# A hybrid diffusion trunk on one core: the first pairs of modulation weights are loaded, summed and turned into columns in another order

### What does this kernel compute?

```python
def adaln(cond, w, b):
    return (jax.nn.silu(cond) @ w + b).reshape(cond.shape[0], N_MOD, D_MODEL)

def modulate(x, g, shift, scale):
    return rms_norm(x, g) * (1 + scale) + shift

    x = x + 0.5 * m[:, 2] * swiglu(modulate(x, norm_g[0], m[:, 0], m[:, 1]), ffn_in[0], ffn_out[0])
```

### What does the change do?

Six edits, all in the opening. SP issues pair 3 ahead of unit 1. The copy of the sums moves from DVE to ACT, where it stands between the norms of the blocks. The columns are made by two transposes of the whole 128 rows, and DVE adds the four partial sums with a reduction of 128 x 4 from PSUM before it makes shift and scale. PE's order from sums 2 on is written out: tiles of unit 1 come later, and a tile of block k-1 now stands between sums k and columns k. 14 matmuls of constants are put at four places (6, 4, 2 and 2). ACT's split of unit 1 stands after the norm of block 2, DVE's after `low(0, 3)`.

```diff
                     load_pair(0)
                     load_unit(u0)
-                    load_pair(1)
-                    load_pair(2)
+                    for k in range(1, 4):
+                        load_pair(k)
                     load_unit(u0 + 1)
-                    for k in range(3, KT):
+                    for k in range(4, KT):
                         load_pair(k)
...
+                if n == 0:
+                    part_copy(0)
                 act.wait_ge(stat_done, n + 1)
...
+            def part_copy(k):
+                act.wait_ge(mod_used, k + 1)
+                if k >= 2:
+                    act.wait_ge(cols_done, k - 1)
+                nc.scalar.activation(mod_part[:, k % 2, :], ps[:, SUM_BANK[k % 2], 0:PAIR], ACT.Copy).then_inc(part_copied, 1)
...
             split(0)
-            norm(0, 0, 2)
-            split(1)
-            norm(0, 2, KT)
+            for d in range(KT):
+                norm(0, d, d + 1)
+                if d == 2:
+                    split(1)
+                if d + 1 < KT:
+                    part_copy(d + 1)
             split(2)
...
             def first_modulation(k):
                 dve.wait_ge(cols_done, k + 1)
-                nc.vector.tensor_scalar(m_shift[:, 0, k, :], ps[:, 7, 0:2], vec_a[:, A_BMOD + k:A_BMOD + k + 1], None, ALU.add)
+                at = 16 + 4 * (k % 2)
+                groups = ps[:, 7, 0:PAIR].rearrange("p (q j c) -> p q c j", q=PAIR_TILES, c=COND_GROUP)[:, :, 0:2, :]
+                dve.wait_ge(dve_self, mark(nc.vector.tensor_reduce(
+                    stat[:, at:at + 4].rearrange("p (q c) -> p q c", q=PAIR_TILES), groups, axis=AX.X, op=ALU.add)))
+                nc.vector.tensor_scalar(m_shift[:, 0, k, :], stat[:, at:at + 2], vec_a[:, A_BMOD + k:A_BMOD + k + 1], None, ALU.add)
...
-                    ins = mm(ps[:, 7, 2 * q:2 * q + 2], mod_part[:, k % 2, q * P:(q + 1) * P], mod_pick[:, 0:2], start=True, stop=True)
+                    ins = nc.tensor.transpose(ps[:, 7, q * P:(q + 1) * P], mod_part[:, k % 2, q * P:(q + 1) * P], ident[:])
...
             norm_spread(0)
+            keep_busy(BUSY_PAIRS[0])
             mod_sums(1)
+            keep_busy(BUSY_PAIRS[1])
             mod_columns(1)
...
-            for k in range(KT):
-                if k + 2 < KT:
-                    mod_sums(k + 2)
-                pe.wait_ge(a_ready, k + 1)
-                first_tile(0, k)
-                if k >= 2:
-                    first_tile(1, k - 2)
-                if k + 2 < KT:
-                    mod_columns(k + 2)
+            mod_sums(2)
+            first_tile(0, 0)
+            mod_columns(2)
+            mod_sums(3)
+            first_tile(0, 1)
+            mod_columns(3)
+            keep_busy(BUSY_PAIRS[2], 3)
+            first_tile(0, 2)
+            keep_busy(BUSY_PAIRS[3], 3)
+            mod_sums(4)
+            first_tile(0, 3)
+            mod_columns(4)
+            first_tile(1, 0)
+            first_tile(1, 1)
+            for k in range(5, KT):
+                mod_sums(k)
+                first_tile(0, k - 1)
+                mod_columns(k)
+                first_tile(1, k - 3)
+            first_tile(1, 5)
+            first_tile(0, KT - 1)
             first_tile(1, KT - 2)
             first_tile(1, KT - 1)
...
+BUSY_PAIRS = [6, 4, 2, 2]
```

More of the change, by code:

```diff
@@ L905, in split @@
                                         ALU.subtract).then_inc(lo_done, 1)
-            def part_copy(k):
-                dve.wait_ge(mod_used, k + 1)
-                if k >= 2:
-                    dve.wait_ge(cols_done, k - 1)
-                nc.vector.tensor_copy(mod_part[:, k % 2, :], ps[:, SUM_BANK[k % 2], 0:PAIR]).then_inc(part_copied, 1)
             def first_modulation(k):
                 dve.wait_ge(cols_done, k + 1)
-                nc.vector.tensor_scalar(m_shift[:, 0, k, :], ps[:, 7, 0:2], vec_a[:, A_BMOD + k:A_BMOD + k + 1], None, ALU.add)
-                nc.vector.tensor_scalar(m_scale[:, 0, k, :], ps[:, 7, 2:4], scale_bias[:, k:k + 1],
+                at = 16 + 4 * (k % 2)
[3 more added lines that the diff above has]
+                nc.vector.tensor_scalar(m_shift[:, 0, k, :], stat[:, at:at + 2], vec_a[:, A_BMOD + k:A_BMOD + k + 1], None, ALU.add)
+                nc.vector.tensor_scalar(m_scale[:, 0, k, :], stat[:, at + 2:at + 4], scale_bias[:, k:k + 1],
                                         vec_a[:, A_NORM_G + k:A_NORM_G + k + 1], ALU.add, ALU.mult).then_inc(first_mods, 1)
@@ L1139, in _ @@
                                         ALU.add).then_inc(first_sums, 1)
-            part_copy(0)
             inverse_rms(0)
             dve.wait_ge(dve_self, biased)
[L1143 to L1156, removed]
+            for k in range(KT):
+                first_modulation(k)
                 dve.wait_ge(first_mods, k + 1)
                 scaled(0, k)
-                if k + 1 < KT:
-                    part_copy(k + 1)
+                if k == 0:
+                    split(0)
                 low(0, k)
-                if k + 1 < KT:
-                    first_modulation(k + 1)
+                if k == 3:
+                    split(1)
             split(2)
@@ L1522, in norm_spread, with keep_busy @@
                         ins.then_inc(bc_done, 1)
-            def keep_busy(n):
+            def keep_busy(n, bank=IDLE_BANK):
                 for _ in range(n):
-                    mm(ps[:, IDLE_BANK, 0:P], ones[:], ident[:], start=True, stop=True)
+                    mm(ps[:, bank, 0:P], ones[:], ident[:], start=True, stop=True)
             def norm(n):
@@ L1620, in _ @@
             token_sums(ps[:, 0, :], n_acc[:], 0, True).then_inc(stat_done, 1)
-            pe.wait_ge(pick_ready, 1)
             mod_columns(0)
             norm_spread(0)
+            keep_busy(BUSY_PAIRS[0])
             mod_sums(1)
+            keep_busy(BUSY_PAIRS[1])
             mod_columns(1)
             def first_tile(m, k):
+                pe.wait_ge(a_ready, k + 1)
                 if k == 0:
```

### What does the profiler show before the change?

The page is one execution under the profiler, slowest core; times in us unless marked ns, Lnnn a source line. Parts: engine busy times, 40 slices in busy tenths (PEclk is TensorE's granted clock), DMA queues, the critical chain, the costliest instruction groups (busy, mean ns, idle before and its releaser), DMA issues.

```text
span 1385.0 us, 21119 instructions
## 1 busy us (share of the span) xinstructions
PE 1368.4 (99%) x8065; PEld 1331.5 (96%) x8065; DVE 972.3 (70%) x1474; ACT 552.5 (40%) x758; POOL 47.8 (3%) x50
## 2 busy tenths in 40 slices
PE   7999999999999999999999999999999999999999
PEld 6999999999948999999999999999998999999999
DVE  5698889948885988888339888888386588443522
ACT  4433333235476643333226433332274463333320
POOL 0000000011001200000002000000020100000000
PEclk8999999999999999999999999999999999999999
DMA  9766567533411465564334666665334253333331
GB/s 378 301 228 226 225 222 248 200 135 118 141 57 62 161 235 216 228 226 178 122 122 170 228 224 229 227 238 172 124 108 176 99 209 137 132 121 136 137 126 72
DMA packets 48758, 245.65 MB, mean 177 GB/s; under 512 B 6336, under 2 KB 10688, under 8 KB 28096
## 3 DMA queue, kind: packets, MB, share of 16 engines
q1 hardware_dynamic: 48416, 244.80, 48.3%
q10 hardware_dynamic: 288, 0.13, 0.0%
HBM read 240.80 MB, written 1.70 MB: 175 GB/s over the span
## 4 chain that ended last, share of the span: by engine, by line
PE 96%; DVE 2%; DMA 1%; ACT 1%; SPq 0%; issue 0%; DVEq 0%; ACTq 0%
PE ps L1419 30%; PE ps L1421 30%; PE ps L1420 30%; DMA m_raw<-in_w_pairs 1%; PE ps L1825 1%; PE ps L1827 1%; PE ps L1826 1%; PE ps L1480 0%; DVE conv L1182 0%; PE ps L1754 0%; PE ps L1496 0%; PE ps L1716 0%; PE ps L1728 0%; DVE smax L1253 0%; PE ps L1854 0%; PE ps L1743 0%
## 5 line engine op out<-in xcount | busy, mean ns | idle before, releaser
L1419 PE MATMUL ps<-a_hi,w_hi 128*128 128x384 f32 x1552 | 522.3, 337 | 0.5 <-DVE a_lo L990 0.3
L1420 PE MATMUL ps<-a_lo,w_hi 128*128 128x384 f32 x1552 | 519.3, 335 | 0.0
L1421 PE MATMUL ps<-a_hi,w_lo 128*128 128x384 f32 x1552 | 519.2, 335 | 0.0
L904 DVE TENSOR_TENSOR w_lo<-w_raw,w_hi 128x2048 fp32r<-128x2048 f32 x153 | 352.0, 2302 | 176.9 <-ACT w_hi L594 176.8
L594 ACT ACTIVATE w_hi<-w_raw 128x2048 fp32r<-128x2048 f32 x153 | 291.7, 1910 | 247.3 <-DMA w_raw<-in_w_units 247.1
L926 DVE SCALAR_TENSOR_TENSOR m_raw<-m_raw 128x1024 f32<-128x1024 f32 x256 | 299.2, 1218 | 0.0
L1419 PEld LDWEIGHTS ps<-a_hi,w_hi 128*128 128x128 f32 x1552 | 291.8, 188 | 6.6 <-issue 3.4
L1420 PEld LDWEIGHTS ps<-a_lo,w_hi 128*128 128x128 f32 x1552 | 291.9, 188 | 0.1
L1421 PEld LDWEIGHTS ps<-a_hi,w_lo 128*128 128x128 f32 x1552 | 291.8, 188 | 0.0
L1421 PE MATMUL ps<-h_hi,w_lo 128*128 (+1 forms) x704 | 235.2, 334 | 0.0
L1419 PE MATMUL ps<-h_hi,w_hi 128*128 (+1 forms) x704 | 235.2, 334 | 0.0
(11 more groups left out here) (198 smaller groups left out, 862.8 us busy)
## 6 DMA issues: line engine op xcount, KB each, us to landing
w_raw<-in_w_units SPq DMA_DIRECT2D x153, 1024.0 KB, 4.8
m_raw<-in_w_rows SPq DMA_DIRECT2D x128, 512.0 KB, 5.5
m_raw<-in_w_pairs SPq DMA_DIRECT2D x5, 1024.0 KB, 13.7
p_raw<-in_w_pairs SPq DMA_DIRECT2D x3, 1024.0 KB, 24.9
m_raw<-padded SPq DMA_DIRECT2D x32, 53.4 KB, 2.4
x<-in_x_cols SPq DMA_DIRECT2D x2, 768.0 KB, 5.2
out<-x SPq DMA_DIRECT2D x8, 192.0 KB, 1.9
m_raw<-in_c_ctx SPq DMA_DIRECT2D x1, 512.0 KB, 7.9
```

Source lines behind the costliest of these rows:

```text
L904: nc.vector.tensor_tensor(w_lo[:, slot(u), :], w_raw[:, slot(u), :], w_hi[:, slot(u), :].bitcast(FP32), ALU.subtract).then_inc(lo_done, 1)
L1419: mm(out, whi, mhi, start=start, stop=False)
L1420: mm(out, whi, mlo, start=False, stop=False)
L1421: return mm(out, wlo, mhi, start=False, stop=stop)
```

### How fast was the old version?

| | |
|---|---|
| median of 3 runs | 1386.48 us |
| profiled execution, its own time | 1386.83 us |
| its span, first to last instruction | 1385.0 us |
| PE busy | 1368.4 us, 99% |
| DVE, ACT busy | 972.3 us (70%), 552.5 us (40%) |
| mean granted PE clock | 0.995 |

### What was expected?

PE, busy 99%, bounds the kernel outside the opening. 4.61 us gained, less 3.15 (ACT's order), 1.34 (constants), 1.48 (loop waits, 0.33 there before), 0.45 (unit 2), with 0.2 back (columns): +1.28, forecast 1388.0 us, range 1385.2 to 1390.6.

### Faster or slower?

The edit hardly moved the run time (+0.29%).

The changed kernel takes 1389.78 us, the median of 16 runs (1387.97 to 1391.18); the kernel before, over 16 runs, 1385.38 us (1384.51 to 1388.22). The ratio is 1.0029, with a 95% interval of 1.0022 to 1.0036: slower by 0.3%, more than the 0.2% that can be told from no change. The profiled execution of the changed kernel took 1388.95 us, its span 1387.1; it is 2.1 us longer than the profiled execution before, and the rest of the 4.4 us lies in executions without a trace.

The account below looks back on a forecast made before the run.

Parts of the forecast that it names:

- The idle at columns 3: PE idles 3.15 us ahead of columns 3 (27.30), since ACT's copy of sums 3 stands behind unit 1's split.
- Rival B: Unit 1 lands as soon as the copy needs it, no stall on ACT: -1.2 us, 1385.4; chance 0.10.
- The loop and unit 2: PE waits 0.51, 0.51 and 0.46 us at tiles (0, 5) to (0, 7); unit 2 starts at 51.68.
- Rival C: DVE's reduction for the columns takes near 0.4 us: +0.9, 1388.9; chance 0.62 together with the forecast.
- The last four constants "in full": Behind columns 3, ahead of sums 4: nothing waits there any more, so these matmuls cost 1.34 us in full.
- Whatever time the opening gains or loses goes through to the end one for one: PE bounds all after the opening, so the shift of unit 2's start, +1.28 us from 50.40, reaches the end.
- Rival A: PE's clock falls in the idle at columns 3: 1.7 us lost, 1389.7, up to near 1392; chance 0.28.
- the point from which it was to decide: The clock fall decides once the idle exceeds 1.36 + 1.05 us, columns 3 later than about 26.5.
- The base: Times before that +1.28 us was added to: profiled execution 1386.83, giving 1388.11, and the median, giving 1387.76.

Follow-up runs that it names:

- Copy first: Changed kernel with ACT copying sums 3 ahead of its split of unit 1: 1388.31 us, ratio 1.0011.
- Rows later: Changed kernel with DVE's six row products between units 3 and 4 moved to the end of the FFN: 1388.48 us, ratio 1.0023.
- changed again: The changed kernel, unedited, measured again beside the kernel before: 1390.8 us, ratio 1.0032.
- no late constants: Changed kernel without the last four matmuls of constants: 1390.68 us, ratio 1.0031.
- old columns: Changed kernel with columns made as before, by two matmuls against `mod_pick` without a reduction: 1390.76 us, one run.
- old load order: Changed kernel with unit 1 loaded ahead of pair 3, as before: 1389.85 us, ratio 1.0028.
- turn ahead: Changed kernel with ACT's copy ahead of its split, no constants behind columns 3, a whole turn between columns k and tile (0, k): 1386.43 us, ratio 1.0005.
- before filled: Kernel before with five constants ahead of sums 1 and three ahead of columns 1: 1387.88 us, ratio 1.0008.
- turn filled: Changed kernel with ACT's copy ahead of its split, tile (0, 2) then six constants behind columns 3, turns reordered: 1385.81 us, ratio 0.9994.

### Why was the prediction right and wrong?

The time lies in the range of 1385.2 to 1390.6, but 1.8 us over the 1388.0 forecast, and on the side of "slower by over 0.2%", which had 0.28. "No change" had 0.65 and did not hold.

*The idle at columns 3: right.* ACT's copy behind the split of unit 1, columns 3 at 26.97 (27.30 predicted), an idle of 2.38 us (3.15). The idle is shorter from both ends: the split started 0.22 us earlier than I had put it, and PE came later, since sums 3 began at 22.25 and not 22.0, held by pair 3 and not by the copy of sums 2. Copy first shows its worth: 1.9 us at equal clock. Rival B is out.

*The loop and unit 2: right.* Three waits of 0.51, 0.51 and 0.47 (0.51, 0.51, 0.46), a turn of 4.10 (4.11), unit 2 at 51.44 (51.68), the reduction 0.17 us long. Rival C is out. That the waits fit to the hundredth is luck: the row counts from the end of sums, and from start to start the first two are 0.58, since two transposes took 0.14 us of PE's time and not 0.30, and the tile behind them 1.22 and not 1.15. The turn does not feel this, because the wait takes up what PE saves.

*The last four constants "in full": wrong.* They were to cost 1.34; they took 0.90, and leaving them out won nothing. Two errors: a constant at full clock takes less than the 0.335 us of the earlier trace rows, which begin at the start of the program (the 0.37 and 0.53 for two here), and the wait at tile (1, 0) behind them, set by DVE's split of unit 1, was put at nothing. The errors nearly cancel, which is luck too: columns 4 came 0.79 us ahead of the sum (31.45 against 32.24), tile (1, 0) only 0.28 (32.26 against 32.54).

*"Whatever time the opening gains or loses goes through to the end one for one", read at unit 2: wrong, and the largest error that the traced pair shows.* The start of unit 2 was the wrong point to watch. It had 0.7 us of slack, which the prediction itself took off; the next place where PE depends on DVE, unit 4, had none. The lateness to carry on was that of `n_full` of block 7, which I had at 46.21, 1.96 late; measured, it was 1.72, and so was the lateness of unit 4 and (1.71) of the cut. The profiled execution took 1388.95, which is 2.12 over the one before, where 1.28 was forecast; 0.4 of the 2.12 lies behind the cut. Rows later shows the cause: without the row products in front, DVE's split of unit 4 makes nobody wait.

*Rival A: right place, price too high, chance open.* Five profiles have the idle ahead of columns 3 unfilled, 2.1 to 2.8 us long. The clock fell in it or right behind it in three of them (changed again after 2.38 us, no late constants after 2.78, rows later after 2.13) and held in two (the first after 2.38, old columns after 2.29), so the point from which it was to decide, 2.41 us of idle (1.36 + 1.05), did not decide. In the one pair of executions of the same kernel the fall cost 0.57 us at unit 2, not 1.7, since it takes the place of a wait. How often it falls there is not shown: 16 of 23 executions had a mean clock of 0.996 or less and none of the 11 with the place filled, but the mean does not say where the clock fell, and the profiles of copy first and old load order stand at 0.996 with the fall at 13 to 15 us and none at columns 3. Whether the falls at 313 and 401 also come more often after the change stays open. The rule of the Trainium skill that transposes do not count the way matmuls do ("TensorE: Matmul & The Clock Gate", Part 4, PE-mode transpose) is neither borne out nor contradicted: the clock was down from 26.41 in one execution, before the transposes began at 26.89, and full in the other with the same transposes.

*The base: it hid part of the error.* I added to a profiled execution of 1386.83 us and a median of 1386.48; over 16 runs the median before is 1385.38. From that base the same sum gives 1386.7, and the range, moved down with it by 1.3, would end at 1389.3, below the measured 1389.78. So it is luck of the base that the time lies in the range. What the prediction was about, the difference, is 4.40 us where 1.28 was forecast: the traced pair shows 0.84 of the 3.1 between them, and the other 2.3 lies in executions without a trace.

*What the edits say of the whole.* Copy first takes the loss from 0.29% to 0.11%, and turn ahead, which changes PE's order too, to 0.05%, with an interval that holds no change. So practically the whole loss hangs on the order of ACT's and PE's queues, and not on the load order or the form of the columns (no late constants and old load order won nothing, nor did old columns in its single run). How that order makes the untraced part, by more falls of the clock or otherwise, stays open.

### What carries over to other kernels?

When an opening hands over to a steady stage, follow the lateness of the engine that feeds it past the first hand-over, to every later place without slack: here 1.72 us showed at unit 4 where 1.04 showed at unit 2. Before a short copy is placed behind a long instruction on its engine, ask what that instruction waits for: one that waits for a DMA stops everything behind it. And cut profiles at a point behind the change before comparing them: here the untouched part alone moved by 2.9 us.

### What did the runs show of the hardware?

- The place of the half-clock stretches differs between executions of one program (26.4 to 29.8 or none for the changed kernel), and they came in lengths of 3.4, 6.8 and 10.2 us. The part behind the cut took 1075.2 us without one, about 1076 with one near 313, 1077 with one near 400, and 1078 with both, except in old load order, which had both (315 and 400) and took 1077.0.
- A fixed count of constants is not a fixed time: the 22 at the start took 6.50 us in one profile and 7.95 in another (7.37 in the earlier trace rows). In five profiles (copy first, old load order, before filled, rows later, turn filled) PE then idled 1.0 to 1.6 us for pair 0, and the clock fell at 13.1 to 14.5; in the other nine, with 0.9 us or less, it did not fall there. Behind the fall the constants of the next place took 2.3 to 2.8 us (1.5 for six at full clock), and sums 1 began 1.3 to 2.2 us later than in the profile of the changed kernel (16.27; for before filled, than in that of the kernel before, 16.02). A filler that ends too early can make the next filler too long.
- ACT copies 128 x 256 from PSUM in 0.38 us on average, DVE in 0.417.
